# Weight sums, token parts and a shared row buffer in a seven-product FFN up projection

## The chip, the cores and the metric

The kernel runs on one core of a Trainium2 chip. The metric is the device time of one execution in microseconds. A core has TensorE (PE, matrix products), VectorE (DVE), ScalarE (ACT), GpSimd (POOL), and SyncE (SP), which here issues DMAs. Each engine works through its own instructions in order, and the engines meet only at semaphores.

## The reference, cut to what matters

Two decoder layers over 1024 prompt tokens and 8 sample tokens (1032 columns in all), model width 1024. Each layer has a mixer and then a convolutional feed-forward network:

```python
def causal_dwconv(u, buf, w):
    ...
    y = ext[:, 0:t] * w[0]
    for j in range(1, CONV_W):
        y = y + ext[:, j:j + t] * w[j]
    return y, ext[:, t:]

def conv_ffn(h, w_up, conv_w, w_down, buf):
    u, new_buf = causal_dwconv(h @ w_up, buf, conv_w)
    a, g = jnp.split(u, 2, axis=-1)
    return (jax.nn.silu(a) * g) @ w_down, new_buf
```

`w_up` has 5632 columns, which are 44 tiles of 128, or 22 pairs (one tile of `a`, one of `g`). The convolution has three taps.

## The kernel before

The up projection is called twice, `up0` and `up1` (argument `s` is 0 or 1, the stage). In each, the first pair of tiles is computed in the plain way. The other 21 pairs are computed by `body(q)`, q from 0 to 20, one call a step, with a block scheme that needs seven products of half size in place of eight. A product is 24 matmuls of 258 columns (`product_of`, L2580): every f32 operand is split into a high and a low f16 part, and high*high, high*low and low*high are added in PSUM. A step is 168 matmuls. On PE the products of a step follow in the order p2, p6, p7, p5, then p1 of the next step, then p3, p4.

The scheme needs sums of blocks of the weights and of the tokens.
- Weights: two tiles of 1024 columns lie in `W[:, 0]` and `W[:, 1]` and are loaded by SyncE for the step to come, `W[:, 0]` when its last reader is through (L735), `W[:, 1]` likewise (L738). Four sums of 128x512 go to `SUMS` (`weight_sums`, `weight_last_sum`, L1940 to L1947). ACT makes the f16 high parts (`part`, L1273), DVE the low parts (`low`, L1921). Parts of the whole tiles go to `AP2`, parts of sums to `SP2`. `low_a` makes the low part of the whole tile (1024 columns), `low_sums` of three sums (1536 columns), `low_last` of the fourth sum and of a block of the second tile.
- Tokens, once for each stage: four blocks `TF[0..3]` are made by DVE (`sums`, L2019), the high part by ACT (`token_high`, L1293), the low part by DVE (`token_low`, L1951), into `T2P[0..3]`. p6 reads `T2P[1]`, p7 `T2P[2]`, p5 `T2P[0]`, p4 `T2P[3]`.

The results leave PSUM by ACT copies (L1307, L1336, L1343, L1352) and DVE sums (L1966) into two rows `UF[0]`, `UF[1]`. The convolution of a row is a scaling by ACT (L1356, L1365) into `YF[0]`, `YF[1]` and two taps by DVE (L1899 and the small L1900 each). Then ACT takes the silu of `YF[0]` (L1312), DVE multiplies the two rows (`product`, L1963), ACT makes the high part of the result z (`high`, L1316) and POOL the low part (L863), into `Z2`. POOL also copies the last columns of each row (`copies`, L857, L858), and DVE's write of the next row's second half waits for these copies. The product z goes into a buffer of its own, `ZF`, except in the last step; ACT's next write of `YF[0]` waits for DVE's product (`zm_here`).

The order on each engine is the order in which the code is written; `over_pairs` calls the first and the last two bodies singly and the 18 between in a hardware loop. Semaphores that matter here: `raw_in` (weights landed), `sum_here` (two a step), `part_hi`, `part_lo` (four a step each), `tm_hi` (token high parts), `zm_here`, `zhi_here`, `z_here` (z made, its high part, its low part).

Of the kernel before, what the change touches and what calls it, by code (L numbers as in the profile page):

```python
# [21 lines left out]
ALU = mybir.AluOpType  # L22
# [105 lines left out]
def program(nc, x, wk8, wdn, small, cst, hmask, s_hgrn, wgate, pages, cmp_t, slc_kt, slc_v, win_kt, win_v, state_win,  # L128
            w1, w2, pe_t, csn, bias_w, bias_s, tri, table, table_c, s_ff, w_ff, s_sc, w_sc,
            o_y, o_hgrn_p, o_hgrn_s, o_cmp_p, o_slc_p, o_win_p, o_cmp_s, o_slc_s, o_win_s, o_sc, o_ff):  # L130
    with ExitStack() as ctx:
# [115 lines left out]
        ZF = reg((KF - 1) * TT, TT)  # L247
# [158 lines left out]
        sum_here = sem("sum_here")  # L406
        part_hi = sem("part_hi")
# [3 lines left out]
        tm_dve = sem("tm_dve")  # L411
        prod_full = sem("prod_full")
# [177 lines left out]
        def over_pairs(engine, body, per=None):  # L590

            body(0, first=True)
            if per is None:
                with engine.Fori(0, (WP - 3) // 2) as i:
                    for q in (1, 2):
                        body(q, i)
            else:
                with per.turns((WP - 3) // 2, 14) as i:
                    for q in (1, 2):
                        body(q, i)  # L600
# [189 lines left out]
        def _(pool):  # L790
# [62 lines left out]
            def ffn_rows(s, tiles, pairs):  # L853
# [6 lines left out]
                def low_z(p, i=None, last=False):  # L860
                    row = Z2[:, ds(p if i is None else i * 2 + p, 1), :, :]
                    pool.wait_ge(zhi_here, at(i, 2, pairs + p + 1))
                    pool.tensor_tensor(row[:, :, 1, :], (YF[0] if last else ZF).unsqueeze(1), row[:, :, 0, :], ALU.subtract  # L863
                                       ).then_inc(z_here, 1)
# [9 lines left out]
                low_z(KF - 1, last=True)  # L874
# [7 lines left out]
            ffn_rows(0, 0, 0)  # L882
# [13 lines left out]
            ffn_rows(1, 2 * KF + KD, KF)  # L896

        @block.scalar
        def _(act):
# [366 lines left out]
            def ffn_up(name, s, tiles, pairs):  # L1266
# [24 lines left out]
                def token_high(turn, b):  # L1291
                    act.wait_ge(tf_here, 12 * s + (6, 9, 9, 12)[turn])
# [21 lines left out]
                def high(p, i=None, last=False):  # L1314
                    act.wait_ge(zm_here, at(i, 2, pairs + p + 1))
                    act.activation(Z2[:, ds(p if i is None else i * 2 + p, 1), 0, :], (YF[0] if last else ZF).unsqueeze(1), ACT.Copy  # L1316
                                   ).then_inc(zhi_here, 1)

                def body(q, i=None, first=False, last=False):
# [20 lines left out]
                    high(q, i)  # L1340
# [30 lines left out]
                token_high(0, 1)  # L1371
# [5 lines left out]
                token_high(2, 0)  # L1377
# [8 lines left out]
                high(KF - 1, last=True)  # L1386
# [24 lines left out]
        def _(dve):  # L1411
# [502 lines left out]
            def ffn_up(name, norm, s, tiles, pairs):  # L1914
# [22 lines left out]
                def weight_sums(q, i=None):  # L1937
                    for half in range(2):
                        dve.wait_ge(raw_in[half], at(i, 32, 16 * (n0 + q + 1)))
                    own.up(dve.tensor_tensor(SUMS[:, 2], W[:, 1, 0:D // 2], W[:, 1, D // 2:D], ALU.add))  # L1940
                    dve.tensor_tensor(SUMS[:, 1], W[:, 0, 0:D // 2], W[:, 1, 0:D // 2], ALU.subtract)
                    own.settle()
                    dve.tensor_tensor(SUMS[:, 0], SUMS[:, 2], W[:, 0, 0:D // 2], ALU.subtract).then_inc(sum_here, 1)

                def weight_last_sum(q, i=None):
                    dve.wait_ge(sum_here, at(i, 4, 2 * (n0 + q) + 1))
                    dve.tensor_tensor(SUMS[:, 3], W[:, 0, D // 2:D], SUMS[:, 0], ALU.subtract).then_inc(sum_here, 1)  # L1947

# [10 lines left out]
                def product(p, i=None, last=False):  # L1959
# [822 lines left out]
```

## Time and profile before

| | |
|---|---|
| median of 3 runs | 2817.88 us (2817.79 to 2821.99) |
| the profiled execution | 2817.79 us, its span 2816.1 us |
| PE busy | 2571.2 us (91%), 19111 matmuls |
| DVE busy | 1671.6 us (59%) |
| ACT busy | 1215.7 us (43%) |
| POOL busy | 598.6 us (21%) |

Busy time is the union of an engine's instructions over the span. Matmuls are pipelined, so the recorded length of one (about 270 ns) is over twice their distance. Where an engine's rows overlap by 0.08 us, its instructions are issued back to back.

### The profile page before, as it was taken

How to read it: one execution, taken by the hardware profiler on the slowest of the kernel's cores; microseconds unless marked ns; L12 is line 12 of the kernel's file. 1: busy time of each engine (PE TensorE's matmuls, PEld its weight loads, DVE VectorE, ACT ScalarE, POOL GpSimd, SP SyncE). 2: the span in 40 equal slices, each digit the busy share in tenths (PEclk: the TensorE clock that was granted, in tenths of full speed). 3: DMA queues.
4: the chain of work that ended last, by engine and by line, in shares of the span. 5: the costliest groups of instructions: out<-in, count | busy, mean ns of one | idle time of the engine just before them, and what ended most of it. 6: DMA issues, size and time to landing. Idle time of an engine off the chain costs nothing.

```text
span 2816.1 us, 50414 instructions
## 1 busy us (share of the span) xinstructions
PE 2571.2 (91%) x19111; PEld 1908.6 (68%) x19111; DVE 1671.6 (59%) x2613; ACT 1215.7 (43%) x1737; POOL 598.6 (21%) x544
## 2 busy tenths in 40 slices
PE   5888988899788798899999999999997999999997
PEld 2666666665566554788887666566664888887664
DVE  8255454415899847888887123433239888884123
ACT  4665656331677724555554111211125555553111
POOL 0312303213444400232333000011101233332000
PEclk9899999999999899999999999999998999999998
DMA  3322222365000032111112211111112111113111
GB/s 128 87 58 67 76 77 86 111 191 157 1 1 1 3 108 93 53 52 60 55 56 86 96 51 36 46 52 45 53 64 77 53 60 54 58 60 128 51 51 61
DMA packets 118107, 190.32 MB, mean 68 GB/s; under 512 B 17505, under 2 KB 84434, under 8 KB 117586
## 3 DMA queue, kind: packets, MB, share of 16 engines
q1 hardware_dynamic: 97218, 167.81, 18.7%
q0 software_dynamic: 3792, 12.58, 1.4%
q10 hardware_dynamic: 16960, 8.16, 1.0%
q8 instruction: 80, 1.31, 0.2%
q14 instruction: 57, 0.47, 0.1%
HBM read 169.92 MB, written 22.76 MB: 68 GB/s over the span
## 4 chain that ended last, share of the span: by engine, by line
PE 71%; DVE 15%; ACT 5%; issue 4%; SPq 3%; DMA 1%; POOL 0%; ACTq 0%; DVEq 0%; POOLq 0%
PE PS L2132 32%; PE PS L2580 27%; ACT xT L971 2%; DVE R L1756 2%; SPq L625 2%; DVE R L1426 2%; PE PS L2112 2%; SPq L628 2%; PE PS L2165 2%; PE PS L2233 1%; DVE R L1735 1%; DVE hT L1431 1%; PE PS L2400 1%; DVE R L1420 1%; PE PS L2462 1%
## 5 line engine op out<-in xcount | busy, mean ns | idle before, releaser
L2132 PE MATMUL PS<-hT,R 128*128 128x344 f16 x4104 | 605.6, 310 | 6.8 <-DVE R L570 5.2
L2132 PEld LDWEIGHTS PS<-hT,R 128*128 128x128 f16 x4104 | 402.0, 98 | 207.9 <-DVE R L570 3.4
L2132 PE MATMUL PS<-R 128*128 128x344 f16 x3276 | 478.2, 309 | 3.6 <-DVE xT L1966 3.6
L570 DVE SCALAR_TENSOR_TENSOR R<-W,R 128x1024 f16<-128x1024 f32 (+1 forms) x102 | 145.4, 1426 | 533.2 <-ACT R L564 532.6
L2132 PEld LDWEIGHTS PS<-R 128*128 128x128 f16 x3276 | 320.4, 98 | 161.1 <-issue 4.1
L564 ACT ACTIVATE R<-W 128x1024 f16<-128x1024 f32 (+1 forms) x102 | 117.6, 1154 | 581.6 <-PE PS L2132 541.2
L2580 PE MATMUL PS<-R 128*128 128x258 f16 x3024 | 344.7, 274 | 16.5 <-issue 16.5
L2580 PEld LDWEIGHTS PS<-R 128*128 128x128 f16 x3024 | 294.2, 97 | 60.5 <-issue 17.0
L1899 DVE SCALAR_TENSOR_TENSOR xT<-xT 128x1024 f32<-128x1024 f32 x176 | 225.5, 1281 | 98.1 <-ACT xT L1356 92.3
L2580 PE MATMUL PS<-hT,HM 128*128 128x258 f16 x2016 | 237.2, 274 | 5.3 <-DVE HM L1921 5.3
L2580 PE MATMUL PS<-hT,R 128*128 128x258 f16 x2016 | 229.4, 273 | 1.4 <-ACT xT L1343 1.4
L2580 PEld LDWEIGHTS PS<-hT,HM 128*128 128x128 f16 x2016 | 196.6, 98 | 33.0 <-issue 3.0
L2580 PEld LDWEIGHTS PS<-hT,R 128*128 128x128 f16 x2016 | 195.7, 97 | 28.8 <-ACT xT L1343 2.0
L857 POOL COPY xT<-xT 128x2 f32 (+1 forms) x88 | 58.4, 664 | 703.7 <-DVE xT L1900 703.7
L863 POOL TENSOR_TENSOR R<-R 128x1032 f32 (+1 forms) x42 | 144.1, 3431 | 114.8 <-ACT R L1316 114.8
L971 ACT ACTIVATE xT<-xT 64x1024 f32<-64x1024 f32 x64 | 124.9, 1951 | 55.2 <-DMA xT<-cmp_t 54.0
L2462 PE MATMUL PS<-R 128*128 128x256 f16 (+1 forms) x296 | 76.4, 280 | 53.7 <-DVE R L1756 31.3
L2112 PE MATMUL PS<-hT,R 128*128 128x344 f16 x360 | 75.2, 361 | 37.9 <-DVE hT L1431 35.1
L847 POOL TENSOR_SCALAR R<-R 128x63 f32<-128x63 f32 (+8 forms) x66 | 79.9, 1225 | 135.8 <-DVE R L1774 126.3
L1756 DVE SCALAR_TENSOR_TENSOR R<-PS,R 128x512 f16<-128x512 f32 (+1 forms) x160 | 99.5, 644 | 11.9 <-ACT R L1177 10.6
L1921 DVE SCALAR_TENSOR_TENSOR R<-xT,R 128x1536 f16<-128x1536 f32 x84 | 101.9, 1216 | 0.7 <-ACT R L1273 0.7
L1177 ACT ACTIVATE R<-PS 128x512 f16<-128x512 f32 (+1 forms) x160 | 85.4, 563 | 32.3 <-PE PS L2477 29.9
(332 smaller groups left out, 3785.3 us busy)
## 6 DMA issues: line engine op xcount, KB each, us to landing
W<-wk SPq DMA_DIRECT2D x154, 512.0 KB, 3.5
W<-wdn SPq DMA_DIRECT2D x32, 704.0 KB, 4.1
xT<-cmp_t SPq DMA_DIRECT2D x256, 64.0 KB, 1.9
xT<-x SPq DMA_DIRECT2D x16, 516.0 KB, 7.3
x_kept_in<-xT SPq DMA_DIRECT2D x16, 516.0 KB, 5.0
xT<-x_kept_in SPq DMA_DIRECT2D x16, 516.0 KB, 6.2
o_y<-hT SPq DMA_DIRECT2D x6, 688.0 KB, 3.4
o_win_s<-state_win POOLq DMA_DIRECT2D x1, 4088.0 KB, 24.1
```

Source lines behind the costliest of these rows:

```text
L564: act.activation(to[:, n, 0, 0:width], W[:, n, 0:width], ACT.Copy, scale=UNIT).then_inc(wh_here, 1)
L570: dve.scalar_tensor_tensor(to[:, n, 1, 0:width], W[:, n, 0:width], UNIT, to[:, n, 0, 0:width], ALU.mult, ALU.subtract).then_inc(w_split, 1)
L863: pool.tensor_tensor(row[:, :, 1, :], (YF[0] if last else ZF).unsqueeze(1), row[:, :, 0, :], ALU.subtract).then_inc(z_here, 1)
L971: act.activation(XD[64 * i:64 * i + 64, :, g, :], XS[64 * g:64 * g + 64, i], ACT.Copy).then_inc(sides_here, 1)
L1177: act.activation(PT[:, turn % TURNED, 0, 0:cols], PS[:, TURN_BANKS[turn % 3], 0:cols], ACT.Copy, scale=PRODUCT).then_inc(th_here, 1)
L1756: dve.scalar_tensor_tensor(PT[:, turn % TURNED, 1, 0:cols], PS[:, TURN_BANKS[turn % 3], 0:cols], PRODUCT, PT[:, turn % TURNED, 0, 0:cols], ...
L1899: own.up(dve.scalar_tensor_tensor(y[:, 0:T], row[:, r:r + T], weight(r), y[:, 0:T], ALU.mult, ALU.add))
L1921: dve.scalar_tensor_tensor(to, of, scale, hi, ALU.mult, ALU.subtract).then_inc(part_lo, 1)
L2112: ins = pe.matmul(wide(u)[:, m, :], weights[half], src[:, other, cols], start=(first and half == other == 0), stop=(last and half == 1))
L2132: ins = pe.matmul(wide(u)[:, m, :], weights[half], src[:, other, m * TW:(m + 1) * TW], start=(first and half == other == 0), stop=(last an ...
L2462: pe.matmul(out, v, high, start=(g == b == 0), stop=False, skip_group_check=True)
L2580: ins = pe.matmul(PS[:, banks + m, 0:HW], weights(half, k), src[:, k, other, m * HW:(m + 1) * HW], start=(opens and k == half == other == ...
```

## The change

- The four weight sums of each step move from DVE to POOL (`sums` in `ffn_rows`), ahead of that step's copies and its low part of z. A new semaphore `s1_here` orders them, and `part_lo` of the step before keeps them off `SUMS` until it is read.
- Two of the four token low parts (for `T2P[0]` and `T2P[2]`) move to POOL, after the first weight sums. The order of the four token blocks changes, and `low_a(0)` comes after the first row's taps.
- `ZF` is gone: z is written over `YF[0]`. DVE's product no longer waits for `z_here`, and ACT's next write of `YF[0]` waits for `z_here` (POOL's low part of z) instead of `zm_here`.
- In ACT's `body` the high part of z comes after the high parts of the weight sums, and the high part of the fourth sum comes ahead of the scaling into `YF[0]`.

```diff
@@ POOL, ffn_rows
+                def sums(q, i=None):
+                    n = n0 + q
+                    for half in range(2):
+                        pool.wait_ge(raw_in[half], at(i, 32, 16 * (n + 1)))
+                    if n:
+                        pool.wait_ge(part_lo, at(i, 8, 4 * n))
+                    pool.tensor_tensor(SUMS[:, 2], W[:, 1, 0:D // 2], W[:, 1, D // 2:D], ALU.add).then_inc(s1_here, 1)
+                    pool.tensor_tensor(SUMS[:, 1], W[:, 0, 0:D // 2], W[:, 1, 0:D // 2], ALU.subtract)
+                    pool.wait_ge(s1_here, at(i, 2, n + 1))
+                    pool.tensor_tensor(SUMS[:, 0], SUMS[:, 2], W[:, 0, 0:D // 2], ALU.subtract).then_inc(sum_here, 1)
+                    pool.wait_ge(sum_here, at(i, 4, 2 * n + 1))
+                    pool.tensor_tensor(SUMS[:, 3], W[:, 0, D // 2:D], SUMS[:, 0], ALU.subtract).then_inc(sum_here, 1)
...
                 def body(q, i=None, first=False, last=False):
+                    if not last:
+                        sums(q + 1, i)
                     copies(q, 1, i)
-                    low_z(q, i)
+                    low(q, i)
                     copies(q + 1, 0, i)
 
+                pool.wait_ge(t_here, KD * TN * (norm + 1))
+                pool.wait_ge(x_kept, 16 * KD * (s + 1))
+                sums(0)
+                for turn, b in enumerate((0, 2)):
+                    pool.wait_ge(tm_hi, 4 * s + turn + 1)
+                    pool.tensor_tensor(T2P[b][:, :, 1, :], TF[b], T2P[b][:, :, 0, :], ALU.subtract).then_inc(tm_pool, 1)
                 copies(0, 0)
@@ ACT, ffn_up
-                    high(q, i)
                     after("p5")
...
                         part_sums(q + 1, i)
+                    high(q, i)
+                    if not last:
                         hold_first(q + 1, i)
...
-                    act.wait_ge(c12_here, at(i, 2, n + 1))
-                    act.wait_ge(zm_here, at(i, 2, pairs + p))
-                    act.activation(YF[0], UF[0][:, 2:2 + TT], ACT.Copy, scale=tap(0)).then_inc(yi_here, 1)
                     if not last:
                         part_last_sum(q + 1, i)
+                    act.wait_ge(c12_here, at(i, 2, n + 1))
+                    act.wait_ge(z_here, at(i, 2, 1 + pairs + p))
+                    act.activation(YF[0], UF[0][:, 2:2 + TT], ACT.Copy, scale=tap(0)).then_inc(yi_here, 1)
@@ DVE, ffn_up
-                    dve.wait_ge(z_here, at(i, 2, 1 + pairs + p))
-                    dve.tensor_tensor(YF[0] if last else ZF, YF[0], YF[1], ALU.mult).then_inc(zm_here, 1)
+                    dve.tensor_tensor(YF[0], YF[0], YF[1], ALU.mult).then_inc(zm_here, 1)
...
                         low_a(q + 1, i)
-                        weight_sums(q + 1, i)
...
-                    if not last:
-                        weight_last_sum(q + 1, i)
...
-                sums(0, "12", "11")
-                low_a(0)
-                dve.wait_ge(tf_here, 12 * s + 3)
-                sums(1, "22", "t1")
+                sums(0, 0, "12", "11")
+                sums(1, 2, "22", "12")
+                sums(2, 1, "22", "t1")
+                sums(3, 3, "t2", "21")
                 dve.wait_ge(x_kept, 16 * KD * (s + 1))
-                weight_sums(0)
...
-                sums(2, "22", "12")
-                token_low(1, 1)
-                weight_last_sum(0)
...
                 taps(YF[0], UF[0], old(0), weight(0), y_here)
-                token_low(2, 2)
-                token_low(3, 0)
-                dve.wait_ge(tf_here, 12 * s + 9)
-                sums(3, "t2", "21")
+                low_a(0)
+                token_low(3, 1)
                 low_sums(0)
-                low_last(0)
...
                 taps(YF[1], UF[1], old(1), weight(1), tg_here)
+                low_last(0)
@@ PE, up
-                        pe.wait_ge(tm_dve, 4 * s + 1)
+                        pe.wait_ge(tm_dve, 2 * s + 1)
...
-                        pe.wait_ge(tm_dve, 4 * s + 2)
+                        pe.wait_ge(tm_pool, 2 * s + 2)
```

## Rows read from the trace of the kernel before

**Rows 1.** The page, its first line.

```profile
span 2816.1 us, 50414 instructions
```

**Rows 2.** Busy time by windows: the two up projections, second step to last (start:end, length, then each engine).

```profile
core 0: us, PE busy (x) PEld busy (x) DVE busy (x) ACT busy (x) POOL busy (x), PEclk, DMA share, GB/s
1160.40:1512.78 352.38, 352.38 (x3195) 309.49 (x3193) 308.27 (x381) 197.16 (x228) 116.19 (x95) 1.00 0.18 57
2192.00:2544.40 352.40, 352.40 (x3195) 309.51 (x3193) 308.20 (x381) 195.96 (x228) 115.50 (x95) 1.00 0.19 57
```

**Rows 3.** Waits from 1180 to 1480 us, longest in total (us, times, longest).

```profile
POOL xT L857 <- DVE xT L1900: 164.8, 33, 8.3
...
```

**Rows 4.** Timeline of one step: start, length, engine, line, operation [idle before].

```profile
1197.10 1.28 DVE L1899 SCALAR_TENSOR_TENSOR xT<-xT 128x1024 f32<-128x1024 f32 x1 [2.11 <-ACT xT L1356]
...
1200.13 8.12 PE L2580 MATMUL PS<-R 128*128 128x258 f16 x72
...
1200.98 0.68 DVE L1921 SCALAR_TENSOR_TENSOR R<-W,R 128x512 f16<-128x512 f32 x1
...
1201.84 0.33 SPq L738 DMA_DIRECT2D W<-wk  x1
...
1205.10 1.22 DVE L1963 TENSOR_TENSOR R<-xT 128x1032 f32<-128x1032 f32 x1
1206.24 1.22 DVE L1921 SCALAR_TENSOR_TENSOR HM<-W,HM 128x1024 f16<-128x1024 f32 x1
1206.45 1.06 ACT L1316 ACTIVATE R<-R 128x1032 f32 x1 [2.79 <-DVE R L1963]
...
1207.79 3.48 POOL L863 TENSOR_TENSOR R<-R 128x1032 f32 x1 [2.70 <-ACT R L1316]
...
1208.09 2.81 PE L2580 MATMUL PS<-hT,HM 128*128 128x258 f16 x24
...
1208.58 0.68 DVE L1943 TENSOR_TENSOR xT<-xT,W 128x512 f32<-128x512 f32 x1
1209.18 0.69 DVE L1966 SCALAR_TENSOR_TENSOR xT<-PS,xT 128x516 f32<-128x516 f32 x1
1209.30 1.48 ACT L1273 ACTIVATE R<-xT 128x1536 f16<-128x1536 f32 x1 [0.41 <-DVE xT L1943]
1209.78 2.04 DVE L1947 TENSOR_TENSOR xT<-W,xT 128x512 f32<-128x512 f32 x1
...
1211.74 1.75 DVE L1921 SCALAR_TENSOR_TENSOR R<-xT,R 128x1536 f16<-128x1536 f32 x1
...
1214.35 1.16 ACT L1356 ACTIVATE xT<-xT 128x1032 f32<-128x1032 f32 x1 [0.16 <-ACT xT L1352]
...
1215.69 1.28 DVE L1899 SCALAR_TENSOR_TENSOR xT<-xT 128x1024 f32<-128x1024 f32 x1 [2.20 <-ACT xT L1356]
```

**Rows 5.** Single lines, length in ns (shortest/median/longest): POOL's 128x512 operations, DVE's fourth sum.

```profile
L811 POOL TENSOR_TENSOR R<-R x28: 1257/1500/2280, 83.1 to 451.1; 128x512 f32<-128x512 f32 x28
...
L1947 DVE TENSOR_TENSOR xT<-W,xT x42: 674/2036/2042, 1126.6 to 2538.2; 128x512 f32<-128x512 f32 x42
```

**Rows 6.** Timeline of the start of the first stage.

```profile
1114.20 2.44 DVE L2019 TENSOR_TENSOR R<-R 128x688 f32<-128x688 f32 x3
...
1124.38 2.30 DVE L1951 TENSOR_TENSOR R<-R 128x2064 f16<-128x2064 f32 x1
...
1124.92 5.46 PE L2580 MATMUL PS<-hT,HM 128*128 128x258 f16 x48
...
1138.64 9.52 PE L2580 MATMUL PS<-R 128*128 128x258 f16 x72 [8.26 <-issue]
...
1146.34 3.30 POOL L863 TENSOR_TENSOR R<-R 128x1032 f16<-128x1032 f32 x1 [3.44 <-ACT R L1316]
1147.56 3.16 DVE L1921 SCALAR_TENSOR_TENSOR HM<-W,HM 128x1024 f16<-128x1024 f32 x1
...
1150.78 4.41 PE L2580 MATMUL PS<-hT,HM 128*128 128x258 f16 x24 [2.63 <-DVE HM L1921]
```

**Rows 7.** DMA issues: operation, times, size of one, median us from issue to landing.

```profile
W<-wk SPq DMA_DIRECT2D x154, 512.0 KB, 3.5
```

More of the change, by code:

```diff
@@ L406, in program @@
         sum_here = sem("sum_here")
+        s1_here = sem("s1_here")
         part_hi = sem("part_hi")
@@ L597, in over_pairs @@
             else:
-                with per.turns((WP - 3) // 2, 14) as i:
+                with per.turns((WP - 3) // 2, 12) as i:
                     for q in (1, 2):
@@ L850, in _, with ffn_rows @@
                     mix_parts((n - 28) // 8)
-            def ffn_rows(s, tiles, pairs):
+            def ffn_rows(s, norm, tiles, pairs):
+                n0 = s * WP
+                def sums(q, i=None):
[10 more added lines that the diff above has]
+                    pool.tensor_tensor(SUMS[:, 3], W[:, 0, D // 2:D], SUMS[:, 0], ALU.subtract).then_inc(sum_here, 1)
                 def copies(p, n, i=None):
@@ L858, in copies, with low @@
                     pool.tensor_copy(FS[:, ds(t, 1), 0, :], UF[n][:, T + 2:T + 2 + NB].unsqueeze(1)).then_inc(st_here, 1)
-                def low_z(p, i=None, last=False):
+                def low(p, i=None):
                     row = Z2[:, ds(p if i is None else i * 2 + p, 1), :, :]
                     pool.wait_ge(zhi_here, at(i, 2, pairs + p + 1))
-                    pool.tensor_tensor(row[:, :, 1, :], (YF[0] if last else ZF).unsqueeze(1), row[:, :, 0, :], ALU.subtract
+                    pool.tensor_tensor(row[:, :, 1, :], YF[0].unsqueeze(1), row[:, :, 0, :], ALU.subtract
                                        ).then_inc(z_here, 1)
                 def body(q, i=None, first=False, last=False):
+                    if not last:
+                        sums(q + 1, i)
                     copies(q, 1, i)
-                    low_z(q, i)
+                    low(q, i)
                     copies(q + 1, 0, i)
+                pool.wait_ge(t_here, KD * TN * (norm + 1))
[4 more added lines that the diff above has]
+                    pool.tensor_tensor(T2P[b][:, :, 1, :], TF[b], T2P[b][:, :, 0, :], ALU.subtract).then_inc(tm_pool, 1)
                 copies(0, 0)
@@ L873, in ffn_rows @@
                 copies(KF - 1, 1)
-                low_z(KF - 1, last=True)
+                low(KF - 1)
                 pool.wait_ge(st_here, 2 + tiles + 2 * KF)
@@ L1312, in silu, with high @@
                     act.activation(YF[0], YF[0], ACT.Silu).then_inc(silu_here, 1)
-                def high(p, i=None, last=False):
+                def high(p, i=None):
                     act.wait_ge(zm_here, at(i, 2, pairs + p + 1))
-                    act.activation(Z2[:, ds(p if i is None else i * 2 + p, 1), 0, :], (YF[0] if last else ZF).unsqueeze(1), ACT.Copy
+                    act.activation(Z2[:, ds(p if i is None else i * 2 + p, 1), 0, :], YF[0].unsqueeze(1), ACT.Copy
                                    ).then_inc(zhi_here, 1)
@@ L1385, in ffn_up @@
                 silu(KF - 1)
-                high(KF - 1, last=True)
+                high(KF - 1)
             stage_squares("mix_out", 1, 0)
@@ L1935, in low_last @@
                     low(SP2[:, 4, 1, :], W[:, 1, D // 2:D], SP2[:, 4, 0, :], -UNIT)
[L1937 to L1947, printed above, removed]
                 def token_low(turn, b):
@@ L1957, in weight, with product @@
                     return lambda r: FW[:, ds(t, 1), r]
-                def product(p, i=None, last=False):
+                def product(p, i=None):
                     dve.wait_ge(silu_here, at(i, 2, pairs + p + 1))
                     dve.wait_ge(tg_here, at(i, 2, pairs + p + 1))
-                    dve.wait_ge(z_here, at(i, 2, 1 + pairs + p))
-                    dve.tensor_tensor(YF[0] if last else ZF, YF[0], YF[1], ALU.mult).then_inc(zm_here, 1)
+                    dve.tensor_tensor(YF[0], YF[0], YF[1], ALU.mult).then_inc(zm_here, 1)
                 def joined(to, banks, held):
@@ L2011, in ffn_up, with sums @@
                 places = ((0, 688), (516, 344), (172, 860))
-                def sums(b, one, minus):
+                def sums(turn, b, one, minus):
+                    if turn > 1:
+                        dve.wait_ge(tf_here, 12 * s + (3 if turn == 2 else 9))
                     for m, (f, g) in enumerate(places):
@@ L2044, in ffn_up @@
                 taps(YF[1], UF[1], old(1), weight(1), tg_here)
+                low_last(0)
                 over_pairs(dve, body, own)
-                product(KF - 1, last=True)
+                product(KF - 1)
             for k in range(KD):
```

16 lines of the change are left out of this document (7 added, 9 removed).

## The prediction

> **What bounds the kernel now.** I read the page first, for the span, 2816.1 us [rows 1]. Then busy time by windows over the two up projections, the only place the change touches. A stage runs the function `body` 21 times, one step each. From the second step to the last, 19 steps take 352.38 us in the first stage and 352.40 us in the second, 18.55 us a step, with PE busy for all of it and DVE for 308 us (16.2 us a step) [rows 2]. The waits inside the first of these stretches begin with POOL, 164.8 us behind DVE's taps, and PE is not among those who wait [rows 3]. So a step is PE's 168 matmuls, and all else is cover. Last the timeline of one step, to see how thin the cover is [rows 4]: the low part of the next weights (DVE L1921 at 1206.24, 1.22 us) ends at 1207.46 and PE starts the product that needs it at 1208.09. That is 0.63 us of slack.
>
> **What the change does to the cycle around PE.** I follow one cycle from DVE's first tap (L1899 at 1197.10, called 0) to the next (1215.69, i.e. 18.59) [rows 4]. Parts in it:
> - Off DVE: four weight sums of 128x512, three that follow each other after 0.60 us (L1943 at 1208.58, the next operation at 1209.18), the fourth 2.04 us (L1947). On POOL now. DVE gets 0.60 + 0.60 + 0.60 + about 2.0 = 3.8 us a step back. Since DVE is not the bound, this is worth nothing in a step by itself.
> - On POOL: four additions of 128x512 f32. POOL's own such additions take 1.26 us at least [rows 5], so 5.0 us a step, and in POOL's order they stand before the two copies and the low part of z (L863) of that step.
> - A new dependency: z is now kept in YF[0], so ACT's first pass of the next row (L1356) waits until POOL's L863 has read it. Before, it waited only for DVE's product (L1963), which ends 4.95 us ahead of L863 in these rows.
> - ACT makes the high part of z (L1316, 1.06 us) after the high parts of the sums (L1273, 1.48 us), and those wait for POOL's sums.
>
> So tap → weights → POOL sums → ACT → POOL low part → ACT → tap becomes a closed ring without PE. Its length decides.
>
> **The port.** POOL and DVE do not run freely beside each other in this trace. POOL's L863 starts at 1207.79 while DVE runs three two-input operations, the last until 1209.26; it ends at 1211.27, 2.01 us after them, and takes 3.48 us. DVE's L1947 starts at 1209.78 under it and takes 2.04 us, where its shortest takes 0.67 [rows 5], ending 0.55 us after L863. Between them L1966, which reads PSUM, takes its plain 0.69 us under L863 [rows 4]. At the start of the stage the same: L863 3.30 us, and DVE's L1921, 1.22 us elsewhere, 3.16 us behind it [rows 6]. One waits for the whole of the other. I therefore add DVE's two-input operations and POOL's in a row wherever both are ready.
>
> **Length of the ring**, in us from the tap:
> - DVE's second weight low part starts at 3.88 (1200.98), SyncE asks for the weights that overwrite it at 4.74 (1201.84) [rows 4]; they land 3.5 later [rows 7]: 8.24. POOL's first sum can't start before that.
> - DVE starts its product (L1963) at 8.00 and the low part after it. Until POOL's third sum is through, the port has carried 1.14 + 1.22 + 3 x 1.26 = 6.14, in whatever order: 14.1.
> - ACT: 0.13 to start, 1.48 for the high parts: 15.7.
> - POOL meanwhile: fourth sum and its own wait 1.4, two copies 0.3: 15.8. Those copies free DVE's L1966 into the lower half (0.69, plus 0.1 to start), which ends at 16.6, and DVE's L1921 over 1536 columns (1.75) follows: 18.3.
> - ACT's L1316: 15.7 + 1.0 = 16.7; POOL may start 0.28 later, at 17.0, finds the port taken, and ends 2.01 after 18.3: 20.3.
> - ACT's L1356: 0.13 + 1.16: 21.6. The tap 0.15 later: 21.7.
>
> 21.7 against 18.55 is 3.15 us a step. The ring returns 19 times in a stage: 38 x 3.15 = 120 us. PE needs 18.5 of 21.7 and drops out as the bound. Gaps may cost PE speed too: after the idle of 2.63 us before 1150.78, 24 matmuls take 4.41 us and not 2.81, and after that of 8.26 us, 72 take 9.52 us and not 8.12 [rows 4, 6]. At 1.4 to 1.6 us a gap PE would need 20.1 us of 21.7, so I count nothing.
>
> The Trainium skill (SBUF — State Buffer, section "Who interferes with whom") says that a DVE instruction with two SBUF inputs and a GpSimd instruction that reads SBUF exclude each other for the whole instruction, and that the order of issue decides who waits. The rows here agree, down to the PSUM reader that passes. By its order of issue DVE's L1921 (ready at 16.6) goes ahead of POOL's (17.0), as I took it; only 0.4 us lies between them, which is the second rival.
>
> **The start of a stage.** PE stands idle 8.26 us before 1138.64 and 2.63 us before 1150.78 [rows 6]. The new order takes two token operations (L1951) of 2.30 us from DVE and gives them to POOL. No row has them there. POOL's L863 holds the port for 2.01 us for half as many columns, so about 4.2 each with its start, on the same port (bounds: DVE's 2.3 and twice L863's 3.48). The first low part of the weights now comes after 12 token subtractions (2.44 us for three, L2019 at 1114.20) and the first row's taps (two of 1.28 us and two short ones, 2.9): 1114.2 + 9.8 + 2.9 + 1.2, plus one or two sums of POOL, is about 1130, while PE is ready at 1124.92, a new stall of 5 us. The wait for the low sums shrinks from 8.3 to 0 to 3 us; the wait for POOL's two token parts (from about 1130.5, 8.5 us, with 4.0 of DVE between) appears at about 1143; the low part that PE got at 1150.78 comes at about 1152 to 1153. I take +3 us a stage. Bounds: -8 (nothing meets at the port: PE starts that product at about 1143) and +8. The last step has no sums; PE paces it again and at most 3.15 comes back; I take -2.
>
> **Sum**: the profiled execution took 2817.79 us (span 2816.1), and the median of the three runs is 2817.88. 2817.8 + 120 + 2 x (3 - 2) = 2940 us.
>
> **Rivals.**
> 1. *Faster: POOL's work is cover after all.* Without a meeting at the port the ring is 8.24 + 3 x 1.26 + 0.13 + 1.48 + 1.0 + 0.28 + 2.1 + 0.13 + 1.16 + 0.15 = 18.5, just PE's 18.55. Then PE keeps the pace, the start of each stage gives its 8 us, and the result is 2802. It decides if all meetings at the port cost less than 0.1 us a step. Against it stand the 1.3 us that L863 and L1947 each lose now [rows 4]. 9 in 100; another 2 in 100 that this gain and a small loss cancel (2818).
> 2. *L863 gets in before DVE's low sums.* Then it ends at 17.0 + 2.1 = 19.1, DVE's 1.65 behind it at 20.8, and the tap at 20.8 to 20.9: +2.3 a step, 38 x 2.3 + 2 = 89, 2907 us. For it: only 0.4 us decides. 17 in 100.
> 3. *Partly hidden*, ring of 18.8 to 20.2 (the weights land early and POOL's sums all slip in ahead of the product, or POOL adds contiguous tiles faster than 1.26): +10 to +63, 2828 to 2880. 7 in 100.
> 4. *Longer*: POOL loses the port to back-to-back DVE operations more than once (L863 waited for three in a row), or PE's clock falls in the gaps and PE enters the ring: 22.6 or more, above 2975. 7 in 100.
>
> My own forecast (21 to 22.5 a step, 2910 to 2970) has 58 in 100. 2880 to 2975 holds 1.00 - 0.09 - 0.02 - 0.07 - 0.07, about 0.75 to 0.8 with the edges of the neighbours; I set 2875 to 2978. Its own range is 2910 to 2970. Differences under 0.2% (5.6 us) can't be told from none: faster 0.09, same 0.02, slower 0.89.
>
> **What would show it.** Right: in the middle of a stage PE starts the same product every 21.7 us, idle for about 3 us a step, the longest idle piece before the product that needs DVE's low part of the whole weights; ACT's L1356 waits for POOL's low part of z; POOL is busy 9 us or more a step; some of its sums and DVE's product or low part take over 2 us. Wrong: steps of 18.55 with PE never idle, which would mean that the port costs nothing; or POOL's sums well under 1.2 us; or the first product of the stage starting before 1128. The forecast rests most on the two meetings at the port: without the first, the ring is about 2 us shorter, without the second 1 us.

## The result, and the profile after

The changed kernel takes 2940.25 us (median of 4 runs, 2936.16 to 2951.04), the kernel before 2819.93 us beside it. The ratio is 1.0432, 95% interval 1.0401 to 1.0462: slower by 120 us. The profiled execution took 2937.28 us. Its page (span; busy time and share of each engine; the shares of the chain that ended last):

```profile
span 2935.6 us, 50423 instructions
...
PE 2596.9 (88%) x19111; PEld 1913.2 (65%) x19111; DVE 1577.2 (54%) x2441; ACT 1202.6 (41%) x1737; POOL 891.1 (30%) x716
...
PE 41%; DVE 18%; issue 14%; ACT 8%; POOL 7%; SPq 6%; DMA 6%; DVEq 1%; POOLq 0%; ACTq 0%
```

DVE gave up 94 us of busy time and POOL took on 292. The span grew by 119.5 us against [rows 1].

Busy time by windows, second step to last of the first stage, the counterpart of [rows 2], with its columns:

```profile
1168.64:1572.50 403.86, 365.65 (x3212) 313.81 (x3210) 258.96 (x305) 190.54 (x229) 236.53 (x171) 0.98 0.16 50
```

19 steps now take 403.86 us, 21.26 each (21.27 in the second stage), where they took 352.38. PE has the same work and stands idle for 38 us of them, 2.0 a step; its busy time is 13 us longer as well, 365.65 against 352.38 us. POOL is busy 12.4 us a step, far from full, and so are DVE (13.6) and ACT (10.0); PE is busy 19.2 of the 21.26. No engine is the bound.

Five of the longest waits between 1180 and 1570 us, the counterpart of [rows 3] (us in total, times, longest):

```profile
...
DVE xT L1978 <- POOL xT L874: 76.0, 19, 4.1
ACT R L1297 <- POOL xT L866: 70.2, 19, 4.3
...
POOL xT L863 <- DMA W<-wk: 46.9, 18, 2.8
...
PE PS L2585 <- DVE HM L1946: 38.2, 19, 2.6
...
ACT xT L1383 <- POOL R L879: 24.4, 16, 1.8
```

Everybody waits for the next one in the ring: DVE's joined sum for POOL's copies, ACT's high parts for POOL's third sum, POOL's first sum for the weights, ACT's scaling for POOL's low part of z (16 times in 19 steps). PE's own wait is for DVE's low part of the whole weights, as forecast, but PE does not set the length of the ring, as the next view and the experiments show.

The timeline of one step, the counterpart of [rows 4]. L863, L864, L866, L868 are POOL's sums, L879 its low part of z, L1946 DVE's low parts, L1975 the product, L1978 the joined sum, L1297 ACT's high parts, L1340 its high part of z, L1383 the scaling, L1924 the tap:

```profile
1402.24 1.29 DVE L1924 SCALAR_TENSOR_TENSOR xT<-xT 128x1024 f32<-128x1024 f32 x1 [3.51 <-ACT xT L1383]
...
1406.98 0.33 SPq L739 DMA_DIRECT2D W<-wk  x1
...
1410.23 1.23 DVE L1975 TENSOR_TENSOR xT<-xT 128x1032 f32<-128x1032 f32 x1
1410.63 1.95 POOL L863 TENSOR_TENSOR xT<-W 128x512 f32<-128x512 f32 x1 [2.58 <-DMA W<-wk]
...
1411.37 2.29 DVE L1946 SCALAR_TENSOR_TENSOR HM<-W,HM 128x1024 f16<-128x1024 f32 x1
1412.54 2.25 POOL L864 TENSOR_TENSOR xT<-W 128x512 f32<-128x512 f32 x1
...
1413.72 4.18 PE L2585 MATMUL PS<-hT,HM 128*128 128x258 f16 x24 [2.57 <-DVE HM L1946]
1414.75 1.27 POOL L866 TENSOR_TENSOR xT<-xT,W 128x512 f32<-128x512 f32 x1
1416.05 1.48 ACT L1297 ACTIVATE R<-xT 128x1536 f16<-128x1536 f32 x1 [4.26 <-POOL xT L866]
...
1417.44 1.05 ACT L1340 ACTIVATE R<-xT 128x1032 f32 x1
...
1417.65 0.70 DVE L1978 SCALAR_TENSOR_TENSOR xT<-PS,xT 128x516 f32<-128x516 f32 x1 [3.99 <-POOL xT L874]
1418.27 1.75 DVE L1946 SCALAR_TENSOR_TENSOR R<-xT,R 128x1536 f16<-128x1536 f32 x1
...
1418.71 3.31 POOL L879 TENSOR_TENSOR R<-xT,R 128x1032 f32 x1 [1.09 <-ACT R L1340]
1422.16 1.16 ACT L1383 ACTIVATE xT<-xT 128x1032 f32<-128x1032 f32 x1 [0.15 <-POOL R L879]
1423.48 1.28 DVE L1924 SCALAR_TENSOR_TENSOR xT<-xT 128x1024 f32<-128x1024 f32 x1 [3.47 <-ACT xT L1383]
...
1443.43 1.16 ACT L1383 ACTIVATE xT<-xT 128x1032 f32<-128x1032 f32 x1 [1.84 <-POOL R L879]
```

From tap to tap 21.24 us. The two meetings at the port are visible as lengths. First POOL's sums against DVE's product and low part: L863 takes 1.95 us and L864 2.25 where L866, alone, takes 1.27, and L1946 takes 2.29 where [rows 4] have 1.22. Then POOL's low part of z against DVE's low sums: DVE's 1.75 us are unhindered, L879's 3.31 end 2.0 us after them.

The step shown is one of the five in this stretch in which PE is slow after its wait: the 24 matmuls take 4.18 us, and the granted clock from 1415.0 to 1417.2 us is 0.50, the lower of its two levels (1.2 GHz). There ACT's scaling waits only 0.15 us for POOL, since PE's results come late too; in the step after it, as in most, it waits 1.84 us. In the other four of the five it waits 0 to 0.32 us. The slow spells use up PE's lead, but the five steps are no longer than the others (21.26 or 21.27 us from scaling to scaling).

The same matmuls in another step, after a wait just as long:

```profile
1201.04 2.82 PE L2585 MATMUL PS<-hT,HM 128*128 128x258 f16 x24 [2.57 <-DVE HM L1946]
```

The start of the first stage, the counterpart of [rows 6] (L2030 makes the token blocks, L894 is POOL's token low part):

```profile
1115.56 21.62 DVE L2030 TENSOR_TENSOR R<-R 128x688 f32<-128x688 f32 x12
1119.25 1.46 POOL L863 TENSOR_TENSOR xT<-W 128x512 f32<-128x512 f32 x1 [131.27 <-DMA W<-wk]
...
1140.06 1.22 DVE L1946 SCALAR_TENSOR_TENSOR HM<-W,HM 128x1024 f16<-128x1024 f32 x1
1141.34 7.39 PE L2585 MATMUL PS<-hT,HM 128*128 128x258 f16 x48 [14.88 <-DVE HM L1946]
```

Within the first row, three of DVE's 12 subtractions one by one (the fifth, the sixth and the tenth), and POOL's first token part:

```profile
1118.70 0.87 DVE L2030 TENSOR_TENSOR R<-R 128x688 f32<-128x688 f32 x1
1119.49 1.95 DVE L2030 TENSOR_TENSOR R<-R 128x688 f32<-128x688 f32 x1
1127.06 4.65 DVE L2030 TENSOR_TENSOR R<-R 128x688 f32<-128x688 f32 x1
1126.26 4.73 POOL L894 TENSOR_TENSOR R<-R 128x2064 f16<-128x2064 f32 x1
```

DVE's 12 subtractions take 21.62 us, because POOL's four sums and two token parts get in between them, one each: the five before POOL's first sum and the last one take 0.86 to 0.87 us, four take 1.93 to 1.95 (one sum of POOL each), two take 4.65 and 4.76 (one token part each). That is 4.3 us for the sums and 7.7 for the token parts. The first low part of the weights ends at 1141.28, and PE has been idle for 14.88 us by then. The second stage has the same, with 14.55 us.

**Where the 119.5 us of span are.** From scaling to scaling, 19 steps a stage: 19 x (21.257 - 18.546) + 19 x (21.268 - 18.546) = 103.2 us. The start, from the beginning of the last plain matmul to the first scaling: 33.81 us to 41.07 in the first stage, 33.21 to 41.01 in the second, together 15.1. The last step: 16.77 to 15.95 us, twice, so -1.6. The first stage begins 1.4 us later. The remaining 1.4 are not assigned.

### The profile page after: what moved, and what is told of

Same layout as the page of the kernel before. It is cut to its first block, busy times and chain, and to the rows that moved or that the text cites. A ratio compares the mean times of both kernels' runs of the same rounds, so it can differ in the third digit from the quotient of the medians.

```text
span 2935.6 us, 50423 instructions
## 1 busy us (share of the span) xinstructions
PE 2596.9 (88%) x19111; PEld 1913.2 (65%) x19111; DVE 1577.2 (54%) x2441; ACT 1202.6 (41%) x1737; POOL 891.1 (30%) x716
## 4 chain that ended last, share of the span: by engine, by line
PE 41%; DVE 18%; issue 14%; ACT 8%; POOL 7%; SPq 6%; DMA 6%; DVEq 1%; POOLq 0%; ACTq 0%
PE PS L2137 29%; DMA W<-wk 4%; POOL R L879 4%; PE PS L2585 2%; ACT xT L995 2%; DVE R L1781 2%; SPq L626 2%; SPq L629 2%; PE PS L2117 2%; DVE R L1451 2%; ACT xT L1383 2%; POOL xT L866 2%; PE PS L2170 1%; DVE xT L1924 1%; ACT R L1340 1%
## 5 line engine op out<-in xcount | busy, mean ns | idle before, releaser
L2137 PE MATMUL PS<-hT,R 128*128 128x344 f16 x4104 | 604.6, 310 | 5.5 <-DVE R L571 4.5
L2585 PE MATMUL PS<-hT,HM 128*128 128x258 f16 x2016 | 258.9, 289 | 111.1 <-DVE HM L1946 111.1
L1924 DVE SCALAR_TENSOR_TENSOR xT<-xT 128x1024 f32<-128x1024 f32 x176 | 230.2, 1308 | 153.4 <-ACT xT L1383 147.5
L2585 PEld LDWEIGHTS PS<-hT,HM 128*128 128x128 f16 x2016 | 203.9, 103 | 159.0 <-DVE HM L1946 99.5
L863 POOL TENSOR_TENSOR xT<-W 128x512 f32<-128x512 f32 x42 | 81.6, 1942 | 362.2 <-DMA W<-wk 362.2
L1978 DVE SCALAR_TENSOR_TENSOR xT<-PS,xT 128x516 f32<-128x516 f32 x126 | 87.1, 691 | 159.2 <-POOL xT L874 157.7
L879 POOL TENSOR_TENSOR R<-xT,R 128x1032 f32 (+1 forms) x44 | 141.4, 3214 | 55.3 <-ACT R L1340 55.3
L1297 ACT ACTIVATE R<-xT 128x1536 f16<-128x1536 f32 x84 | 88.4, 1053 | 147.1 <-POOL xT L866 147.1
L2467 PE MATMUL PS<-R 128*128 128x256 f16 (+1 forms) x296 | 77.0, 282 | 55.8 <-DVE R L1781 32.6
L913 POOL COPY WG<-R 128x2 f32 x8 | 8.0, 1002 | 370.1 <-DVE R L2075 370.1
```

The source lines that it names most:

```text
L863: pool.tensor_tensor(SUMS[:, 2], W[:, 1, 0:D // 2], W[:, 1, D // 2:D], ALU.add).then_inc(s1_here, 1)
L879: pool.tensor_tensor(row[:, :, 1, :], YF[0].unsqueeze(1), row[:, :, 0, :], ALU.subtract).then_inc(z_here, 1)
L1297: act.activation(to, of, ACT.Copy, scale=scale).then_inc(part_hi, 1)
L1924: own.up(dve.scalar_tensor_tensor(y[:, 0:T], row[:, r:r + T], weight(r), y[:, 0:T], ALU.mult, ALU.add))
L1978: return dve.scalar_tensor_tensor(split_in_two(to), pair_of_banks(banks), 1 / UNIT, split_in_two(held), ALU.mult, ALU.add)
L2137: ins = pe.matmul(wide(u)[:, m, :], weights[half], src[:, other, m * TW:(m + 1) * TW], start=(first and half == other == 0), stop=(last an ...
```

## The experiments

Each edit is against the changed kernel unless it says otherwise. The ratio is always to the kernel before on the same chip, and the changed kernel's is 1.0432. A step is measured between scalings in the middle of a stage; two such rows of one engine and line stand in the fences.

### The two new links of the ring

**zf_back.** z has its own buffer again.

```diff
-                    act.wait_ge(z_here, at(i, 2, 1 + pairs + p))
+                    act.wait_ge(zm_here, at(i, 2, pairs + p))
                     act.activation(YF[0], UF[0][:, 2:2 + TT], ACT.Copy, scale=tap(0)).then_inc(yi_here, 1)
...
-                    dve.tensor_tensor(YF[0], YF[0], YF[1], ALU.mult).then_inc(zm_here, 1)
+                    dve.wait_ge(z_here, at(i, 2, 1 + pairs + p))
+                    dve.tensor_tensor(YF[0] if last else ZF, YF[0], YF[1], ALU.mult).then_inc(zm_here, 1)
```

> The changed kernel with the buffer ZF back, so that ACT's scaling of the next row waits for DVE's product and no longer for POOL's low part of z. Theory A (a ring from the tap over the weights, POOL's sums, ACT, POOL's low part of z and back to the tap sets the step of 21.3 us): the ring is open, what is left is DVE's whole-tile low part, late by one POOL sum, then two products of PE and ACT's copy and scaling, 19.3 to 19.8 us a step, 2865 to 2885 us in all. Rival B (the waits at the port alone make DVE slow, whichever buffer z is in): the same operations meet at the port, so the step stays at 21.3 and the time at 2940. Rival C (the weights' landing is the limit): 21.3 as well.

2873.61 us, ratio 1.0175 (1.0156 to 1.0194). The scaling in two steps:

```profile
1405.02 1.14 ACT L1384 ACTIVATE xT<-xT 128x1032 f32<-128x1032 f32 x1
...
1424.60 1.14 ACT L1384 ACTIVATE xT<-xT 128x1032 f32<-128x1032 f32 x1
```

19.58 us a step, 1.7 less than with the change. The ratio falls from 1.0432 to 1.0175: taking the shared buffer away brings back 2.6%, over half of the loss.

**high_first.** Shared buffer kept, ACT's high part of z back ahead of the high parts of the sums.

```diff
                         token_high(3, 3)
+                    high(q, i)
                     after("p5")
...
                         part_sums(q + 1, i)
-                    high(q, i)
-                    if not last:
```

> The changed kernel with ACT's high part of z back ahead of the high parts of the weight sums; z stays in YF[0]. Theory A: POOL's low part of z can start when POOL is through with the sums and copies, ahead of DVE's low sums, ends 2.5 us earlier than now, and the step falls to about 19.3 us, 2867 us in all. Rival B (port alone): POOL's low part still meets DVE's low sums, only in the other order, so the step stays within 0.3 us of 21.3, 2930 to 2945.

2871.45 us, ratio 1.0175 (1.0155 to 1.0196). Scaling in two steps, and what lies between them:

```profile
1398.63 1.14 ACT L1382 ACTIVATE xT<-xT 128x1032 f32<-128x1032 f32 x1
...
1415.30 2.15 POOL L879 TENSOR_TENSOR R<-xT,R 128x1032 f32 x1
...
1415.99 3.07 DVE L1945 SCALAR_TENSOR_TENSOR R<-xT,R 128x1536 f16<-128x1536 f32 x1
...
1417.97 1.14 ACT L1382 ACTIVATE xT<-xT 128x1032 f32<-128x1032 f32 x1
```

19.34 us. With its input ready early, POOL's low part of z goes first and takes 2.15 us; DVE's low sums behind it take 3.07. The time is that of zf_back although the buffer is still shared: the shared buffer costs only where z's high part is late.

**zf_high.** Both edits together.

> The changed kernel with both repairs: ZF back and ACT's high part of z ahead of the sums' high parts; POOL keeps the weight sums. Ring theory: each repair alone already took POOL's low part of z out of the longest cycle, and what is left (DVE's low part behind one POOL sum at the port, then two products of PE, ACT's copy, the sum's high part and the scaling) has neither in it. So the two do not add: 19.3 us a step, 2868 us. If the two added, 2940 - 67 - 69 would be 2804.

2867.66 us, ratio 1.0167 (1.0151 to 1.0184), 19.33 us a step (19.41 in the second stage). The repairs do not add: each opens the same ring, and behind it lies something that holds the step at 19.3.

**z_before_sums.** A wait is added and nothing else: DVE's low sums also wait for POOL's low part of z.

```diff
+                        dve.wait_ge(z_here, at(i, 2, 2 + pairs + q))
                         low_sums(q + 1, i)
```

> The changed kernel with one wait more: DVE starts its low part of the three sums only after POOL's low part of z. The wait makes DVE later by itself. Theory A with the port: now POOL waits 1.2 us for DVE in the ring; with the order turned over POOL ends at 18.7 after the tap, DVE at 20.4, and the step is 20.4 to 20.5 us, 0.8 less than now, 2910 us. If POOL and DVE did not exclude each other the added wait could only cost: 21.3 or more, 2940 to 2990.

2917.32 us, ratio 1.0334 (1.0315 to 1.0352).

```profile
1403.37 2.14 POOL L879 TENSOR_TENSOR R<-xT,R 128x1032 f32 x1 [1.09 <-ACT R L1340]
1405.64 1.76 DVE L1946 SCALAR_TENSOR_TENSOR R<-xT,R 128x1536 f16<-128x1536 f32 x1 [2.62 <-POOL R L879]
1405.66 1.16 ACT L1383 ACTIVATE xT<-xT 128x1032 f32<-128x1032 f32 x1 [0.65 <-POOL R L879]
...
1426.14 1.16 ACT L1383 ACTIVATE xT<-xT 128x1032 f32<-128x1032 f32 x1 [0.73 <-POOL R L879]
```

20.48 us between these two, 20.4 on average. DVE stands still for 2.62 us and the kernel is about 1% faster than with the change alone, since L879 takes 2.14 us and not 3.31. The ring ran through the second meeting at the port.

### The first meeting, and PE's wait

**sums_on_dve.** The four sums of a step go back to DVE. Shared buffer, ACT's order and the start of the stage stay changed.

```diff
                 def body(q, i=None, first=False, last=False):
-                    if not last:
-                        sums(q + 1, i)
@@ DVE, ffn_up
                         low_a(q + 1, i)
+                        weight_sums(q + 1, i)
...
+                    if not last:
+                        weight_last_sum(q + 1, i)
```

> The changed kernel with the weight sums of the steps back on DVE, where one takes 0.68 us; only the first sums of a stage, two token parts, the shared row buffer and ACT's new order stay as changed. Ring theory: the ring is then 8.0 (tap to product) + 1.1 + 1.2 (low part) + 1.8 (three sums) + 1.6 (ACT's high parts) + 1.0 (z high) + POOL's low part behind DVE's low sums, up to 17.6, + 1.4 = 19.0 us, so 2818 + 38 x 0.5 + 16 (the starts) = 2853. Rival (the shared row buffer alone costs the 2.7 us): 21.3 and 2940.

2847.31 us, ratio 1.0089 (1.0074 to 1.0105).

```profile
1394.91 1.16 ACT L1381 ACTIVATE xT<-xT 128x1032 f32<-128x1032 f32 x1 [0.58 <-POOL R L879]
...
1413.87 1.16 ACT L1381 ACTIVATE xT<-xT 128x1032 f32<-128x1032 f32 x1 [0.60 <-POOL R L879]
```

18.96 us a step. The move of the sums is needed for most of the loss: with the other edits and without it a step is only 0.4 us above PE's 18.55.

**sums_after_low_a.** POOL's sums wait until DVE has made its low part of the whole weights, so these two no longer meet.

```diff
-                    if n:
-                        pool.wait_ge(part_lo, at(i, 8, 4 * n))
+                    if q or i is not None:
+                        pool.wait_ge(part_lo, at(i, 8, 4 * n + 1))
```

> The changed kernel where POOL's sums of a step also wait for DVE's low part of the whole tile, the operation that the profile names as the one PE waits for. DVE then has the port to itself and PE gets that low part 1.1 us earlier. Ring theory: the port has to carry the same two DVE operations and the same sums before ACT can go on, in the other order, so the step stays within 0.4 us of 21.3, rather above, 2940 to 2958. Rival (what PE waits for is the cause): the step falls by 1.1 us, 2898.

2954.13 us, ratio 1.0471 (1.0455 to 1.0487), 21.64 us a step.

```profile
1417.48 1.22 DVE L1948 SCALAR_TENSOR_TENSOR HM<-W,HM 128x1024 f16<-128x1024 f32 x1
1418.76 2.82 PE L2587 MATMUL PS<-hT,HM 128*128 128x258 f16 x24 [1.81 <-DVE HM L1948]
1418.78 1.26 POOL L865 TENSOR_TENSOR xT<-W 128x512 f32<-128x512 f32 x1 [4.62 <-DVE HM L1948]
```

The operation that PE waits for is back at 1.22 us, and PE waits 1.81 us for it each time (32.6 us in 18), where it waited 38.2 us in 19. The step is 0.38 us longer all the same. POOL's sums start 2.0 us later than in the changed kernel, 10.43 us after the tap at 1408.35 and not 8.39, but run unhindered at 1.26 to 1.27 us, so the third ends at 1422.49, 14.14 us after the tap and not 13.78. The intervals of the two ratios overlap; the steps in the traces are the firmer number. The wait that the profile names for PE is a consequence.

**extra_sum.** POOL makes a fifth 128x512 subtraction a step, into memory that nobody reads.

```diff
                     pool.tensor_tensor(SUMS[:, 1], W[:, 0, 0:D // 2], W[:, 1, 0:D // 2], ALU.subtract)
+                    if q or i is not None:
+                        pool.tensor_tensor(EX, W[:, 0, 0:D // 2], W[:, 1, 0:D // 2], ALU.subtract)
```

> The changed kernel with a fifth POOL subtraction of 128x512 f32 in every step, between the second and the third sum, into memory that nobody reads. The ring theory: POOL's sums lie in the ring one after the other, so the step grows by one of them, 1.22 to 1.27 us, to 22.5 us, and the time by 46 to 48 us to 2986. Rival (DVE's low part, delayed by the port, sets the step): the fifth subtraction comes after that low part has passed, so the step stays at 21.3 and the time at 2940.

2988.86 us, ratio 1.0592 (1.0575 to 1.0608).

```profile
1397.11 1.16 ACT L1386 ACTIVATE xT<-xT 128x1032 f32<-128x1032 f32 x1 [2.11 <-POOL R L882]
...
1419.59 1.16 ACT L1386 ACTIVATE xT<-xT 128x1032 f32<-128x1032 f32 x1 [1.60 <-POOL R L882]
```

22.48 us, 1.22 more: the step grows by the length of one sum, though POOL had 8.8 us a step free. POOL's early sums lie on the ring one for one.

### The start of a stage

**start_as_before.** The order of the start as in the kernel before; of it POOL keeps only the first step's sums.

```diff
-                for turn, b in enumerate((0, 2)):
-                    pool.wait_ge(tm_hi, 4 * s + turn + 1)
-                    pool.tensor_tensor(T2P[b][:, :, 1, :], TF[b], T2P[b][:, :, 0, :], ALU.subtract).then_inc(tm_pool, 1)
@@ DVE, ffn_up
-                sums(0, 0, "12", "11")
-                sums(1, 2, "22", "12")
-                sums(2, 1, "22", "t1")
-                sums(3, 3, "t2", "21")
+                sums(0, "12", "11")
+                low_a(0)
+                dve.wait_ge(tf_here, 12 * s + 3)
+                sums(1, "22", "t1")
...
```

> The changed kernel with the start of each stage in the old order: all four token low parts on DVE, the low part of the whole weight tile after the first token block; only the first weight sums stay on POOL. The step is untouched at 21.3. Theory: POOL's long token operations on the shared port and the late low part cost 6 to 8 us a stage, so the time falls by 12 to 16 us, to 2925. Rival: what the start loses is made up in the ring's first turns anyway, and the time stays at 2940.

2932.77 us, ratio 1.0381 (1.0357 to 1.0405), and 21.25 us a step.

The row of PE that answers to 1138.64 in [rows 6]:

```profile
1146.12 9.74 PE L2584 MATMUL PS<-R 128*128 128x258 f16 x72 [9.98 <-issue]
```

The start takes 36.20 and 34.61 us in the two stages, 11.3 us less together than with the change (41.07 and 41.01), of 15.1 lost. Somewhat under the 12 to 16 expected: the remaining 3.8 us fit POOL's first sums, which still run beside DVE's subtractions (in the first stage four of the 12 take 1.78 to 1.94 us, the rest 0.86 or 0.87). The medians of the two versions, compared through their ratios, differ by 0.5% or 14 us, with intervals that just touch; the 11.3 us are read from the starts alone. The spans of the two profiled executions differ by only 2.4 us: the first stage begins 4.4 us later here, and another 4.5 us are lost between the stages and after them, where the two kernels are the same. No run shows why.

### What holds the step at 19.3 us

**copies_first.** zf_high, with POOL's copies of the second row ahead of the sums.

```diff
                 def body(q, i=None, first=False, last=False):
+                    copies(q, 1, i)
                     if not last:
                         sums(q + 1, i)
-                    copies(q, 1, i)
```

> zf_high with POOL's two copies of the second row ahead of the four weight sums of the step instead of behind them. zf_high's step is 19.33 us and its rows fit two closed chains of the same length. One runs through PE: tap, product, the low part of the whole weights (2.30 us beside POOL's sums), 72 matmuls, ACT's copies, scaling, tap. The other runs through POOL and DVE: tap, product, POOL's sums, POOL's copies, DVE's joined sum, low sums (3.07 us beside POOL's low part of z), tap. The move shortens the second alone, since the joined sum no longer waits for the copies (4.0 us a step in zf_high). If the first sets the pace, the step stays at 19.3 us and the time at 2866 us. If only the second does, the step falls to 18.7 us and the time to about 2843 us.

2869.18 us, ratio 1.0176 (1.0158 to 1.0195), 19.33 us a step. The wait of DVE's joined sum for the copies (4.0 us a step, as in the changed kernel) is gone, and the step is not a tenth of a microsecond shorter: DVE waits 2.9 us a step for ACT's high parts in its place. Those low sums end at 1420.30, and yet the tap waits on for ACT's scaling:

```profile
1420.79 1.28 DVE L1924 SCALAR_TENSOR_TENSOR xT<-xT 128x1024 f32<-128x1024 f32 x1 [0.49 <-ACT xT L1383]
```

**unhindered.** copies_first, and the edit of sums_after_low_a.

> copies_first, and POOL's sums also wait until DVE has made its low part of the whole weights, so that this takes 1.22 us again and not 2.3. Both chains are then shorter: through PE by about 1 us (18.3, so PE's own 18.55 takes over), through POOL and DVE by the copies, less 0.4 us for the later sums (18.6 to 18.7). Theory: 18.6 to 18.7 us a step, 2840 to 2845 us; the 22 to 27 us left to the kernel before are the start of the stage (15 us) and 0.1 to 0.2 us a step. Rival: what holds the step at 19.3 us is something else (POOL's own work, or PE slowed after its gaps), and the step stays at 19.3 or gets longer (19.7, as the later sums push the low sums): 2866 to 2882 us.

2857.80 us, ratio 1.0139 (1.0121 to 1.0157).

```profile
1410.08 2.15 POOL L882 TENSOR_TENSOR R<-R 128x1032 f32 x1
...
1410.32 3.52 DVE L1948 SCALAR_TENSOR_TENSOR R<-xT,R 128x1536 f16<-128x1536 f32 x1 [3.92 <-ACT R L1300]
...
1411.68 1.15 ACT L1385 ACTIVATE xT<-xT 128x1032 f32<-128x1032 f32 x1
...
1430.82 1.15 ACT L1385 ACTIVATE xT<-xT 128x1032 f32<-128x1032 f32 x1
```

19.14 us a step: neither the 18.65 of the theory nor the 19.3 of the rival. Taking the first meeting away did help here (it had not in the shared-buffer version), so the chain through DVE's low part, PE and ACT's scaling did set the 19.33, as the wait in copies_first suggests. But the chain through POOL, ACT's high parts and DVE was next at 19.14, not at 18.65: POOL's low part of z starts 0.24 us ahead of DVE's low sums, which then take 3.52 us and end 1.6 us after it. In every version tried with the sums on POOL the step stays above 18.55 us, and at least one meeting at the port is left; no run takes both away.

### Repairing the start of the kernel before

**early_parts.** Against the kernel before. Its own PE gaps in [rows 6] come from DVE's order at the start; low parts are moved forward.

```diff
                     if not last:
-                        low_a(q + 1, i)
+                        if not first:
+                            low_a(q + 1, i)
                         weight_sums(q + 1, i)
...
                 taps(YF[0], UF[0], old(0), weight(0), y_here)
+                low_sums(0)
                 token_low(2, 2)
...
-                low_sums(0)
                 low_last(0)
+                low_a(1)
```

> The kernel before with another order at the start of each stage, on DVE alone: the low part of the first three sums comes right after the first taps (PE waited 8.3 us for it), ahead of two token parts and the last token block, and the low part of the second step's whole tile comes ahead of the second taps. The steps are not touched and stay at 18.55 us. PE's waits of 8.3 us and 2.6 us at the start should shrink to 2 and 1 us, with new ones of 2 to 4 us later: 6 to 8 us less a stage, 2804 us. Rival: DVE has the same work to do before the loop is in swing, so PE waits as long, only elsewhere, 2818.

2810.97 us, ratio 0.9966 (0.9952 to 0.9979): 0.3% faster than the kernel before, a small gain but clear of the interval.

```profile
1129.99 8.12 PE L2582 MATMUL PS<-R 128*128 128x258 f16 x72 [1.70 <-ACT xT L1307]
1138.84 2.82 PE L2582 MATMUL PS<-hT,HM 128*128 128x258 f16 x24 [0.73 <-DVE HM L1921]
...
1144.97 4.48 PE L2582 MATMUL PS<-hT,R 128*128 128x258 f16 x24 [3.30 <-ACT xT L1343]
```

The gaps of 8.26 and 2.63 us are 1.70 and 0.73 now, and a new one of 3.30 has appeared. The start falls from 33.81 and 33.21 us to 29.14 in both stages, 4.4 a stage on average, and the step behind it from 18.67 and 18.75 us to 17.75 and 17.84, another 0.9. That is 5.3 a stage; 6 to 8 were expected.

**early_parts2.** early_parts, and in the first step the joined sum ahead of the token part, and ACT's copy ahead of the high part of z.

> The kernel early_parts with the first step of each stage changed further: DVE sums the lower half of the second row (which PE's last product of that step waits for) before its token low part and weight sums, and ACT copies PSUM before it makes the high part of z. In early_parts PE still waits 3.3 us for that ACT copy and the last product starts 5 us after the one ahead of it. Expected: both about 2 to 4 us earlier, 2 to 3 us less a stage, 2806 us, a ratio to before of 0.995. Rival: DVE's chain up to the first tap of the loop is as long as before, so the second step starts no earlier and the time stays at 2811.

2810.27 us, ratio 0.9968 (0.9955 to 0.9981). No gain over early_parts. The gap of 3.30 us fell to 1.27, and another of 1.51, behind DVE's low sums, opened further on. The start takes 29.73 us in both stages, no less than the 29.14 of early_parts, so the outcome is the rival's: the order on PE's side only moves where the gap lies.

## Why the prediction came out as it did, point by point

The forecast was 2940 us and the measurement 2940.25, but its terms were off, and they cancelled in part: that the two agree within 0.3 us is luck. By its own steps:

- **The bound before.** Steps of 18.55 us by PE with 0.63 us of cover: sums_on_dve (18.96) and the experiments on 19.3 show how little it took to pass it.
- **The ring.** A closed ring without PE sets the step. Shown by zf_back and high_first, each of which opens it at one link and gets 1.7 to 1.9 us a step; by extra_sum (one more sum, 1.22 us more); by sums_after_low_a, in which PE's own wait is shortened to no avail. That the landing of the weights (3.4 us from issue) belongs to the ring, as the prediction has it, is read from the chain of waits in the trace; no run changed it alone.
- **The length of the ring.** 21.7 was forecast and 21.26 measured, so 38 steps bring 103.2 us and not 120. The pieces, counted from the tap, forecast and then measured in the rows above: SyncE asks for the weights 4.74, 4.74; they land 8.24, 8.18; third sum ends 14.1, 13.78; ACT's high part of z ends 16.7, 16.25; low sums end 18.3, 17.78; POOL's low part ends 20.3, 19.78; next tap 21.7, 21.24. Of the 0.46, 0.3 arises at the first meeting: from the start of DVE's product (1410.23) to the end of the third sum (1416.02) it is 5.79 us, where I had added plain lengths up to 6.14. The rest is the smaller handovers after it.
- **The port.** Both meetings came where the prediction put them. The Trainium skill (SBUF — State Buffer, "Who interferes with whom") says that issue order decides who is blocked. The rows agree in both directions: in the changed kernel DVE's low sums were issued 0.44 us ahead and took their plain 1.75 us, while in high_first POOL was 0.69 us ahead and DVE's took 3.07.
- **The second rival** (POOL's low part gets in first, 20.8 us and 2907) did not happen, but z_before_sums forces just that order: 20.4 us a step and 2917. The price was right within 0.5 us a step, and the 0.44 us between the two starts decided.
- **PE's clock.** PE's idle time was forecast at about 3 us a step and is 2.0, as its busy time rose by 0.7 a step. Of the 13 waits of 2.5 to 2.6 us for the low part in the first stage's stretch, five were followed by 24 matmuls of 4.18 to 4.48 us and eight by the plain 2.82; the granted clock over the stretch was 0.98. Nothing was counted for it, and nothing had to be: the steps are no longer for it. But the room was small, since in those five steps PE's path came to within 0.32 us of POOL's.
- **The start of a stage is the step that failed.** +3 us a stage was forecast, +7.3 and +7.8 were measured, at the upper bound of 8. The prediction had DVE's 12 subtractions take 9.8 us, with one or two of POOL's sums added. They took 21.62: all four sums (4.3 us) and both token parts (7.7 us) came in between. The prediction placed the token parts from about 1130.5 on, behind DVE's subtractions, as if DVE's back-to-back operations kept POOL off the port; the one place it had for that is L863 beside three DVE operations [rows 4]. So the first product started at 1141.34 and not at about 1130. The wait for POOL's token parts, forecast at about 1143, did not appear, since they were done at 1135.67. The token parts took 4.09 to 5.08 us, median 4.73, where 4.2 was forecast. start_as_before takes 11.3 of the 15.1 us out of the starts.
- **The last step** gave 0.8 us a stage back where 2 were counted.

Forecast 120 + 6 - 4 = 122, measured 103.2 + 15.1 - 1.6 = 116.7: steps 17 us too long, starts 9 us too short, last steps 2.4 too generous. The other 2.8 us of the span's 119.5 had no term in the sum.

What stays open: why POOL waited through three of DVE's operations in one place and got in between each pair in another. No run varied that alone.

## What to carry to other kernels

When work moves to an idle engine, and a buffer is shared in the same change, follow one full cycle from the changed instruction back to itself before asking which engine is full: here every engine had room and the step still grew by 2.7 us. Add the operations of DVE and POOL in a row wherever both are ready, also between instructions that the one issues back to back. A long wait in the profile is a lead and no proof: the 4.0 us a step for POOL's copies, and PE's own wait, brought nothing where the one was taken away and the other shortened by itself.

## What the runs showed of the hardware

- DVE's back-to-back two-input operations did not keep POOL off the port: 12 of them took 21.62 us with POOL's operations between, 0.87 us each alone, 1.93 to 1.95 with one 128x512 sum of POOL in between, 4.65 and 4.76 with one 128x2064 part.
- Where both have a queue of such operations they take turns, one each: 1.95 and 2.25 us on POOL where 1.27 is plain, 2.29 on DVE where 1.22 is.
- An added wait on DVE (z_before_sums) made the kernel about 1% faster, because it put the long POOL operation first.
- After idle pieces of 2.5 to 2.6 us, 24 matmuls took 2.82 us in eight of 13 cases and 4.18 to 4.48 us in five. In the one looked at (4.18 us), the granted clock was 0.50 in the stretch from 1.3 us after PE had started again.
- POOL's subtraction into 128x2064 f16 took 4.09 to 5.08 us, that of 128x512 in f32 1.27.
